# Six units of the fixed expert loaded ahead of the routing table, and a first step of its own for the first pair of experts

### What does this kernel compute?

```python
def swiglu(h, w_gate, w_up, w_down):
    a = jnp.einsum('bsd,df->bsf', h, w_gate)
    b = jnp.einsum('bsd,df->bsf', h, w_up)
    return jnp.einsum('bsf,fd->bsd', jax.nn.silu(a) * b, w_down)

def moe_swiglu(h, router, w_gate, w_up, w_down):
    logits = jnp.einsum('bsd,de->bse', h, router).astype(jnp.float32)
    vals, idx = lax.top_k(logits, TOP_K)
    gates = jax.nn.softmax(vals, axis=-1)
    combine = jnp.sum(jax.nn.one_hot(idx, N_EXPERTS, dtype=jnp.float32) * gates[..., None], axis=-2)
    y = jnp.zeros_like(h)
    for e in range(N_EXPERTS):
        y = y + combine[..., e:e + 1].astype(h.dtype) * swiglu(h, w_gate[e], w_up[e], w_down[e])
    return y
```

### Which lines change?

The loader brings six units of expert 0 ahead of the table (the up units of its second step beside the four), and the first pair's first two steps have an order of units of their own: 0 to 3 large up and gate of step 1, 4 and 5 large up of step 2, 6 to 9 small up and gate of step 1, then large gate, small up and gate of step 2, and the down units. All three engines follow it in a function of their own; VectorE's sums over the jobs (`rest_of_jobs`) stand behind unit 19. In the routing, the second tile's root comes before the first tile's copies; TensorE turns both tiles before either's logits, with twelve warming calls between; eleven warming calls instead of two stand ahead of the gather. In the second attention, tile 0 is finished before tile 1's last sums. The cleared output banks of the dense SwiGLU go: the first product starts the bank, and the first double step stands ahead of the loop.

```diff
-            def load_steps(pair, a, b):
+            def load_steps(pair, a, b, first=False):
                 r = ROUNDS * pair
-                load_in(MOE0 + 4, r, b)
-                with sp.Fori(1, STEPS) as s:
+                if first:
+                    load_in(MOE0 + 6, r, b)
+                    load_two(MOE0 + 10, r, moe_in[1], a + 2)
+                    load_in(MOE0 + 12, r, b + 2)
+                    load_two(MOE0 + 16, r, moe_out, a)
+                    load_two(MOE0 + 18, r, moe_out, b)
+                else:
+                    load_in(MOE0 + 4, r, b)
+                with sp.Fori(2 if first else 1, STEPS) as s:
                     for g in range(2):
...
             load_in(MOE0, 0, 0)
+            load_two(MOE0 + 4, 0, moe_in[0], 2)
             sp.wait_ge(table_ready, 1)
             small = sp.value_load(jobs_i[0:1, 3:4], min_val=0, max_val=NE - 1)
-            load_steps(0, 0, 2 * STEPS * small)
+            load_steps(0, 0, 2 * STEPS * small, True)
...
             route_root(0)
+            route_root(1)
             route_turned(0)
-            route_root(1)
             n_hi(0)
             route_turned(1)
...
+            def first_steps():
+
+                for i in range(3, 7):
+                    cut(MOE0 + i, 0)
+                large_silu(0, 0, pair_unit(0, 3))
+                cut(MOE0 + 7, 0)
+                put_out(0)
+                large_thi(0, 0)
+                for i in range(8, 11):
+                    cut(MOE0 + i, 0)
+                low_sums_of(0, pair_unit(0, 7))
+                for i in range(11, 13):
+                    cut(MOE0 + i, 0)
+                low_sums_of(1, pair_unit(0, 9))
+                cut(MOE0 + 13, 0)
+                small_silu(0, 0)
+                cut(MOE0 + 14, 0)
+                large_silu(0, 1, pair_unit(0, 11))
+                small_thi(0, 0)
+                for i in range(15, 17):
+                    cut(MOE0 + i, 0)
+                low_sums_of(0, pair_unit(0, 13))
+                for i in range(17, 19):
+                    cut(MOE0 + i, 0)
+                low_sums_of(1, pair_unit(0, 15))
+                for i in range(19, 21):
+                    cut(MOE0 + i, 0)
+                large_thi(0, 1)
+                cut(MOE0 + 21, 0)
+                small_silu(0, 1)
...
-            for t in range(TILES):
+            def patterns_added(t):
                 link(dve.tensor_tensor(oraw[:, t, 0:NH, :], oraw[:, t, 0:NH, :],
                                        free(sm[:, 96 + 16 * t:97 + 16 * t], (1, NH), (0, HD)), ALU.mult))
                 o = oraw[:, t, :, :].rearrange("p i d -> p (i d)")
                 link(dve.tensor_tensor(hn[:, t, 0:256], o[:, 0:256], o[:, 256:512], ALU.add))
+
+            def heads_added(t):
+                o = oraw[:, t, :, :].rearrange("p i d -> p (i d)")
                 dve.tensor_tensor(hn[:, t, 0:256], hn[:, t, 0:256], o[:, 512:NH * HD], ALU.add)
                 memory_out(1, t, hn[:, t, 256:512])
-            for t in range(TILES):
-                xT_lo(T_CAT1, t)
+
+            patterns_added(0)
+            heads_added(0)
+            patterns_added(1)
+            xT_lo(T_CAT1, 0)
+            heads_added(1)
+            xT_lo(T_CAT1, 1)
...
+            def first_steps():
+
+                for i in range(3, 6):
+                    cut_moe(MOE0 + i, 0)
+                large_mul(0, 0)
+                for i in range(6, 8):
+                    cut_moe(MOE0 + i, 0)
+                large_tlo(0, 0)
+                for i in range(8, 13):
+                    cut_moe(MOE0 + i, 0)
+                small_mul(0, 0)
+                for i in range(13, 15):
+                    cut_moe(MOE0 + i, 0)
+                small_tlo(0, 0)
+                large_mul(0, 1)
+                for i in range(15, 20):
+                    cut_moe(MOE0 + i, 0)
+                rest_of_jobs()
...
-            pe.wait_ge(zero_set, 1)
-            clear_y(TILES)
             for t in range(TILES):
                 hidden_t(t, t)
             dense = [turned(t) for t in range(TILES)]
-            with pe.Fori(0, STEPS // 2) as k:
+
+            def dense_steps(k, begin=False):
                 for odd in (1, 0):
                     s, c, even = 2 * k + (2 - odd), FFN0 + 6 * odd, 2 * k + (2 - 2 * odd)
                     products_in(c - 2, even, TILES, s * TILES)
-                    unit_out(c + 2, even, dense, 0)
+                    unit_out(c + 2, even, dense, 0, begin=begin and odd == 1)
                     for t in range(TILES):
                         hidden_t(t, s * TILES + t)
                     unit_out(c + 3, even, dense, 1)
+
+            dense_steps(0, True)
+            with pe.Fori(1, STEPS // 2) as k:
+                dense_steps(k)
...
-            for t in range(TILES):
-                if t > 0:
-                    keep_warm(B_LG[1], 5)
-                norm_transposed(4, T_ROUTE, t)
-                keep_warm(B_LG[1], 1)
+            norm_transposed(4, T_ROUTE, 0)
+            keep_warm(B_LG[1], 12)
+            norm_transposed(4, T_ROUTE, 1)
+            for t in range(TILES):
...
+            def first_steps():
+
+                for i in range(2):
+                    pe.wait_ge(gx_out, 2 + 2 * i)
+                    large_in(MOE0 + i, 0, B_UA, i)
+                for i in range(2):
+                    large_in(MOE0 + 2 + i, 0, B_GA, i)
+                put_turned(0)
+                large_t(0, 0)
+                for i in range(2):
+                    large_in(MOE0 + 4 + i, 0, B_UA, i)
+                for i in range(2):
+                    small_in(MOE0 + 6 + i, 0, B_UB, i)
+                small_in(MOE0 + 8, 0, B_GB, 0)
+                fold(0, 0, 0)
+                small_in(MOE0 + 9, 0, B_GB, 1)
+                pe.wait_ge(tlo_a, 1)
+                large_in(MOE0 + 10, 0, B_GA, 0)
+                fold(0, 0, 1)
+                large_in(MOE0 + 11, 0, B_GA, 1)
+                small_turn(0, 0)
+                for i in range(2):
+                    small_in(MOE0 + 12 + i, 0, B_UB, i)
+                pe.wait_ge(tlo_b, 1)
+                small_in(MOE0 + 14, 0, B_GB, 0)
+                fold(0, 1, 0)
+                small_in(MOE0 + 15, 0, B_GB, 1)
+                pe.wait_ge(put_now, 2)
+                large_out(MOE0 + 16, 0, 0, begin=True)
+                fold(0, 1, 1)
+                large_out(MOE0 + 17, 0, 1, begin=True)
+                large_t(0, 1)
+                for i in range(2):
+                    small_out(MOE0 + 18 + i, 0, i, begin=True)
...
+                if first:
+                    first_steps()
+                else:
+                    head(pair)
+                    step(1, True)
...
-            pe.wait_ge(zero_set, 2)
             pe.wait_ge(lower_set, 1)
-            keep_warm(6, 2)
+            keep_warm(6, 11)
             gather(0, range(KT), B_X_FIRST)
             experts(0, first=True)
```

More of the change, by code:

```diff
@@ L238, in trunk @@
             ylo = sb("ylo", [P, D], F32R, scope=glu)
-            zero = sb("zero", [P, 512], F32R, scope=glu)
             put = sb("put", [P, 2, SEQ], F32R, scope=glu)
@@ L284, in trunk @@
             sem("g_done"), sem("silu_ready"), sem("act_ready"), sem("t_done"), sem("thi_ready"), sem("tlo_ready"))
-        zero_set, ffn_added = sem("zero_set"), sem("ffn_added")
+        ffn_added = sem("ffn_added")
         xtf_ready, logit_done, top_in, top_exp, rank_in, rank_done, comb_ready, table_ready = (
@@ L842, in next_rows, with head @@
                     y_hi(0, b)
-            def experts(pair, first=False, final=False):
-                r = ROUNDS * pair
[L848 to L852, removed]
+            def first_steps():
[27 more added lines that the diff above has]
+                small_silu(0, 1)
+            def head(pair):
+                r = ROUNDS * pair
+                cut(MOE0 + 2, r)
+                act.wait_ge(units_done, pair_unit(pair - 1, PAIR_UNITS - 1))
+                for b in range(2):
+                    y_hi(1, b)
                 for i in range(3, 7):
@@ L862, in experts @@
                 small_silu(pair, 0)
+            def experts(pair, first=False, final=False):
+                r = ROUNDS * pair
                 def step(s, begin=False):
@@ L884, in step @@
                     small_silu(pair, s)
-                step(1, True)
+                if first:
[3 more added lines that the diff above has]
+                    step(1, True)
                 with act.Fori(2, STEPS) as s:
@@ L1208, in _ @@
                 root(2, t)
-            dve.memset(zero[:, :].bitcast(F32), 0.0).then_inc(zero_set, 1)
             for i in range(4):
@@ L1427, in small_tlo, with head @@
                 dve.tensor_tensor(small_t(1), small_turned(), small_t(0).bitcast(F32), ALU.subtract).then_inc(tlo_b, 1)
-            def experts(pair, first=False, final=False):
+            def first_steps():
[15 more added lines that the diff above has]
+                rest_of_jobs()
+            def head(pair):
```

(32 more changed lines are left out.)

### What did one profiled run look like?

How to read it: one execution, slowest core, us unless ns; L and a number is a source line. 1 busy time by engine, 2 the same in 40 slices (tenths; PEclk the granted TensorE clock), 3 DMA queues, 4 the chain that set the end, 5 groups by cost and what they waited for, 6 DMA issues and landing times.

```text
span 1346.6 us, 18370 instructions
## 1 busy us (share of the span) xinstructions
PE 1323.5 (98%) x6289; PEld 1047.8 (78%) x6289; DVE 1114.9 (83%) x948; ACT 973.1 (72%) x904; POOL 13.7 (1%) x26
## 2 busy tenths in 40 slices
PE   9999999999999999999999999999999999999997
PEld 7888888888787787777777777777777778777775
DVE  6575544444655779999999999999999999999998
ACT  6555444444454478888898888888888888888886
POOL 1100000000000000000000000000000000000000
PEclk9999999999999989999999999999999999999999
DMA  9823555555361059999999999999999999999994
GB/s 373 315 82 141 210 189 189 189 187 189 125 221 62 18 230 392 421 422 422 421 422 384 423 422 422 421 422 388 410 422 422 421 422 414 388 421 422 422 421 183
DMA packets 61403, 433.28 MB, mean 322 GB/s; under 512 B 7066, under 2 KB 7241, under 8 KB 10032
## 3 DMA queue, kind: packets, MB, share of 16 engines
q1 hardware_dynamic: 59312, 426.80, 78.4%
q0 software_dynamic: 1888, 5.78, 1.4%
q10 hardware_dynamic: 160, 0.14, 0.0%
HBM read 431.60 MB, written 1.09 MB: 321 GB/s over the span
## 4 chain that ended last, share of the span: by engine, by line
PE 65%; DMA 14%; DVE 10%; ACT 6%; issue 5%; ACTq 0%; DVEq 0%; SPq 0%
PE ps L1511 15%; PE ps L1513 15%; PE ps L1512 15%; DMA raw<-in_moe_down 6%; DVE wlo L1339 5%; DMA raw<-in_moe_gate 4%; DMA raw<-in_moe_up 4%; ACT whi L556 3%; PE ps L1938 3%; PE ps L1937 3%; DVE under_hn L1339 3%; PE ps L1952 2%; PE ps L1953 2%; PE ps L1866 1%; PE ps L1635 1%
## 5 line engine op out<-in xcount | busy, mean ns | idle before, releaser
L556 ACT ACTIVATE whi<-raw 128x2048 fp32r<-128x2048 f32 (+1 forms) x403 | 764.7, 1915 | 106.2 <-PE ps L1513 41.6
L1339 DVE TENSOR_TENSOR wlo<-raw,whi 128x2048 fp32r<-128x2048 f32 x249 | 565.2, 2283 | 13.2 <-ACT whi L556 12.5
L1511 PE MATMUL ps<-whi,xx 128*128 128x512 f32 (+1 forms) x880 | 345.2, 392 | 5.3 <-DVE wlo L944 2.4
L1513 PE MATMUL ps<-whi,xx 128*128 128x512 f32 (+1 forms) x880 | 342.1, 389 | 0.0
L1512 PE MATMUL ps<-wlo,xx 128*128 128x512 f32 (+1 forms) x864 | 335.8, 389 | 0.0
L944 DVE TENSOR_TENSOR wlo<-raw,whi 128x2048 fp32r<-128x2048 f32 (+1 forms) x70 | 158.8, 2274 | 88.9 <-PE ps L1513 62.6
L1511 PEld LDWEIGHTS ps<-whi,xx 128*128 128x128 f32 x880 | 165.2, 188 | 46.2 <-DVE wlo L944 3.8
L1339 DVE TENSOR_TENSOR under_hn<-raw,whi 128x2048 fp32r<-128x2048 f32 x84 | 192.0, 2285 | 7.2 <-ACT whi L556 5.8
L1513 PEld LDWEIGHTS ps<-whi,xx 128*128 128x128 f32 x880 | 165.2, 188 | 34.5
L1512 PEld LDWEIGHTS ps<-wlo,xx 128*128 128x128 f32 x864 | 162.2, 188 | 32.4
L1937 PE MATMUL ps<-whi,xx 128*128 128x512 f32 x392 | 155.8, 397 | 0.0
(11 more groups left out here) (259 smaller groups left out, 1184.5 us busy)
## 6 DMA issues: line engine op xcount, KB each, us to landing
raw<-in_moe_up SPq DMA_DIRECT2D x112, 1024.0 KB, 9.4
raw<-in_moe_gate SPq DMA_DIRECT2D x112, 1024.0 KB, 10.0
raw<-in_moe_down SPq DMA_DIRECT2D x112, 1024.0 KB, 9.7
raw<-in_ffn_up SPq DMA_DIRECT2D x14, 1024.0 KB, 4.9
raw<-in_ffn_gate SPq DMA_DIRECT2D x14, 1024.0 KB, 4.8
raw<-in_ffn_down SPq DMA_DIRECT2D x14, 1024.0 KB, 4.8
raw<-in_dil_w_in SPq DMA_DIRECT2D x10, 1024.0 KB, 4.8
raw<-in_swa_w_in SPq DMA_DIRECT2D x4, 1024.0 KB, 19.1
```

Source lines behind the costliest of these rows:

```text
L556: act.activation(whi[:, c % HIS, 0:span(c)], raw[:, c % RAW, 0:span(c)], ACT.Copy).then_inc(hi_ready, 1)
L1339: dve.tensor_tensor(moe_lo(c), raw[:, c % RAW, :], whi[:, c % HIS, :].bitcast(F32), ALU.subtract)\
L1511: pe.matmul(dst, ahi, bhi, start=start, stop=False)
L1513: return pe.matmul(dst, alo, bhi, start=False, stop=stop)
```

### What were the times without the change?

| | |
|---|---|
| median of 3 runs | 1347.92 us (1347.65 to 1350.37) |
| the profiled execution | 1348.39 us, span 1346.6 us |
| busy | PE 98%, DVE 83%, ACT 72% |
| DMA over the span | 322 GB/s |
| chain that ended last | PE 65%, DMA 14%, DVE 10%, ACT 6%, issue 5% |
| slices 14 to 40 (from 438 us), GB/s | 18 230 392 421 422 422 421 422 384 423 422 422 421 422 388 410 422 422 421 422 414 388 421 422 422 421 183 |

### What was expected?

The weight queue, at its 421 GB/s ceiling, sets the end. Two early units save 5.0 us, eaten by a 1.7 us later table, about 1 of slack and starved buffers: +0.3 us, 1348.2 us, range 1344.6 to 1351.0.

### Did it help?

The edit hardly moved the run time (+0.26%).

| | before | after |
|---|---|---|
| median | 1349.06 us (20 runs, 1346.6 to 1351.46) | 1352.04 us (20 runs, 1348.79 to 1354.99) |
| the profiled execution | 1348.39 us, span 1346.6 us | 1351.72 us, span 1349.9 us |

The ratio after to before is 1.0026, with a 95% interval of 1.0019 to 1.0032: slower by 3 us.

A forecast was written before the change was run, and what follows sets the result against it.

The forecast's parts named there:

- The page's 421 GB/s is the weight queue's ceiling: While the experts run: 1 MB per 2.49 us in nearly every slice, so only an earlier queue end ends the kernel earlier.
- The gather ends 1.7 us later.: Routing: table 1.7 us later; eleven calls (5.0 us) overshoot the 1.99 us wait, gather takes 4.7 us instead of 6.6.
- the second tile's norm ended together with the five calls: Routing before the change: five warming calls took 2.40 us before the second transposes, and the norm ended in the same moment.
- The dropped clearing hid in a wait: nothing.: Dropping the clearing of output banks was claimed to gain nothing, since it hid in a wait.
- After the table the queue is short of free buffers, not of time: Weight queue behind the table: 375 GB/s at 511 to 518 us, landing 5.8 us after issue; VectorE, never idle, frees buffers.
- the 5.0 us of early loading: Two units loaded ahead of the table were to take 5.0 us off the weight queue.
- That eats the 5.0 us ... Sum: +0.3 us.: Early loading's 5.0 us go to a 1.7 us later table, about 1 of slack, the rest starved; +0.3 us overall.
- the outcome in which VectorE's delay stays: Slow end of the range: VectorE's delay of up to 3 us stays, 1351 us; chance of slower 0.21.
- The job sums (1.5 us) go behind unit 19.: VectorE behind the table: sums moved there, and buffers come free 1 to 2 us later with small units behind six large.

### Why was the prediction wrong?

The prediction was 1348.2 us, 0.3 us over the 1347.9 that the kernel before had shown, within 1344.6 to 1351.0; the kernel took 1352.04, 3.0 us over a kernel before that was itself at 1349.06 in the longer series. The main cause: the routing brings the table and the gather's end later (2.6 and 1.2 us in the profiled execution), and 1.5 us of VectorE's sums were put where VectorE sets the pace, while the 2 MB loaded ahead of the table give nothing in return. With the routing put back alone the kernel took 1349.50 us, with the sums put back alone 1349.86, with both 1347.69, on a kernel before of 1348.37.

- **The page's 421 GB/s is the weight queue's ceiling, so that the end moves only with the end of the queue.** Right. From 560 to 700 us the queue moved 422 GB/s in every kernel, and the bytes that had landed by 560 us go with the times to within about 1 us:

| kernel | GB/s, 484 to 560 us | MB, with those ahead | us behind the kernel before at 422 GB/s | measured |
|---|---|---|---|---|
| before | 394 | 29.9 | | |
| changed | 350 | 28.7 | 2.9 | +3.0 |
| routing put back | 364 | 29.8 | 0.4 | +1.1 |
| sums put back | 363 | 29.7 | 0.6 | +1.5 |
| both put back | 370 | 30.2 | -0.7 | -0.7 |
| four units ahead | 380 | 28.9 | 2.5 | +3.5 |
| changed routing in the kernel before | 381 | 29.0 | 2.3 | +1.6 |
| seven warming calls in both places | 363 | 29.7 | 0.6 | +1.0 |

  The megabytes are the rate times 76 us, plus 2.1 where six units go ahead. They come from one profiled execution each, the measured column from medians, and the two differ by up to 1.0 us (four units ahead). With the sums put back the profiled execution was the fastest of twelve, 1348.33 us, which is part of that row's 0.9.

- **"The gather ends 1.7 us later."** Near in size, but by luck, and wrong in its parts. The profiled execution shows 1.2 us, and it was 0.4 us ahead from the start, so 1.6. The twelve warming calls took 5.35 us (5.4 was forecast) and the attention gave 0.5 us (0.6). But the table came 2.6 us later where 1.7 was forecast: the five calls behind the logits took 4.09 us at a granted clock of 0.57, where they had taken 2.4, and the rank products stood behind them. The gather paid it back: its 32 products took 3.7 us, not 4.7. In two other kernels with the same routing (sums put back, four units ahead) the five calls took 2.40 us, and the gather ended 0.7 and 0.5 us later than before. The forecast had also read that the second tile's norm ended together with the five calls ahead of its transposes; in the kernel before the norm ended at 473.26 us and the transposes started at 474.00, so those calls overshot already by 0.7 us.

- **"The dropped clearing hid in a wait: nothing."** Right: the wait grew from 0.22 to 1.13 us, and the work behind it came no earlier.

- **"After the table the queue is short of free buffers, not of time", so the 5.0 us of early loading are eaten.** Right, and the strongest part of it. The engine was wrong for the first part, though: from 506 to 514 us TensorE was busy for 8.00 of 8 us and VectorE for 7.05, so the buffers came free at the pace of TensorE's work, through ScalarE; VectorE's own pace counted around 540 us. With four units ahead in place of six the kernel took 1351.92 us, the same as with six. The queue then ran at 425 GB/s from 506 to 514 us; with six ahead it ran at 313, since it had nothing to load into. (Both kernels have the two delays; the early units were not run with and without each other where the delays are undone.)

- **"That eats the 5.0 us ... Sum: +0.3 us."** This is the step that failed. The sum set the delays against a gain of 5.0 us, as if they could at most use it up; of the 5.0 it named 2.7 (1.7 for the table, 1 of slack), and neither the rest nor the +0.3 had a price. But a gain that waits for free buffers is not there to pay with. Once the queue goes at the pace at which buffers come free, a delay of that pace counts nearly in full. Putting the routing back gave 1.9 to 2.4 us and putting the sums back 1.3 to 1.5 (by medians and by ratios), together 3.2 to 3.9, against the 3.0 to 3.5 that were lost. The prediction named 1351 us, the outcome in which VectorE's delay stays, only as the far end of its range; it was the nearest to what came.

- **"The job sums (1.5 us) go behind unit 19."** The place was read rightly, and not priced. VectorE was at 8.00 of 8 us from 530 to 538 in the changed kernel, and the picks of the next pair came directly behind the sums. TensorE waited 1.2 us, and the queue fell to 378 GB/s from 546 to 560. With the sums back behind unit 7, where VectorE had been idle for 0.5 us, TensorE had no such wait (busy for 8.00 of 8 us instead of 6.77), and the kernel was 1.3 to 1.5 us faster; with the routing put back in both, the sums' place was worth 1.8 to 2.3 us.

What stays open: which part of the routing's delay counts, the table or the gather's end. With seven warming calls in both places the table came 1.9 us later than with the routing put back, the gather ended 0.2 us later, and the times were 1.0 and 1.1 us over the kernel before, which speaks for the gather's end. But with four units ahead the profiled gather ended 0.7 us earlier than in the changed kernel, and the time was the same. Then, with the routing changed alone, 2.3 us of lag at 560 us showed as 1.6 us (0.3 to 2.7) in the time. Whether the rest is the spread between executions, or slack that the stage gives back, the runs don't tell. And with both delays undone, the six units ahead, their order and the 0.5 us from the attention together are worth 0.7 us (up to 2.4, or nothing, by the interval): neither a gain of the early units nor a small cost of the order can be told from that.

### What carries over to other kernels?

Loading ahead pays only as long as the consumers free the buffers at least as fast as the queue fills them. Look for a rate under the ceiling (here 313 to 389 GB/s against 422) and a short time between issue and landing (here 5 to 6 us against 10). If they are there, price every delay of the chain of engines that frees the buffers in full, and the bytes ahead at nothing, until a run shows otherwise. Filler work that keeps a clock up has to be counted against the wait it stands in: twelve calls in a wait that seven fill took 2.2 us too long. Small work that no one waits for belongs where its engine is idle; the same 1.5 us cost 1.3 to 2.3 us more behind unit 19 than behind unit 7.

### What did the runs show of the hardware?

The granted clock fell on a TensorE that the profile shows busy without a gap. In the changed kernel both tiles' logits are 32 products of 8 columns in a row, 3.64 us; right behind them the clock was 0.57 from 478 to 482 us, the lower of the two levels (1.2 of 2.4 GHz) for most of it, and ten warming pieces took 4.09 us. In the kernel with the sums put back behind unit 7, with the very same instructions there, the clock stayed at 1.00:

```profile
475.76 3.50 PE L1917 MATMUL ps<-rw,memkv 128*128 128x8 f32 x30
479.11 2.40 PE L1593 MATMUL ps<-mats 128*128 128x256 f32 x10
```

For the same ten pieces the kernel with four units ahead shows 2.40 us too; the one with seven calls and the one with the changed routing alone show 4.09. So of five profiled executions with these products the drop came in three. That may be why the changed kernel's runs spread over 6.2 us (1348.79 to 1354.99) and those before over 4.9; only the profiled executions show their clock in this place, so it isn't shown. The Trainium skill's page "TensorE: Matmul & The Clock Gate" (What's actually happening) says that the gate's phase differs from run to run of the same kernel; the profiles (0.57 against 1.00) would fit, but each is of another kernel, so no run here shows it for one and the same kernel.

In the kernel before, the 2 us wait for the picks was followed by a gather at a clock of 0.58 that took 6.6 us; behind the same wait it took 5.3 us with the routing put back and 6.8 with the sums put back as well, so this too varies. With warming calls in that wait it took 3.7. The calls did what they are for, but the eleven of them ended 1.5 us after the picks (487.7 against 486.2).
